# A two-layer decoder trunk: the first stage over six weight tiles, a third buffer for gated rows

### Which function is being tuned?

```python
def trunk_layer(h, ...):
    hn = rmsnorm(h, norm_mix)
    z = hn @ w_in                      # columns: u_a, glu_a, glu_b, sc_b, sc_c, sc_h
    ...
    g = glu_a * jax.nn.sigmoid(glu_b)  # the gated rows
    cb, new_conf = causal_dwconv(st_conf, g, conf_dw)      # depthwise, width 31
    cb = layernorm(cb + conf_dw_b, conf_ln_g, conf_ln_b)
    y_b = jax.nn.silu(cb) @ conf_pw + conf_pw_b
    ...                                # pooling mixer y_a, short convolution y_c
    h = h + jnp.concatenate([y_a, y_b, y_c], axis=-1) @ w_out
    ...                                # gated ConvFFN, per-layer embedding
```

### Which lines change?

`first_pairs` covers pairs 0, 1 and 2, six weight tiles, in another order. The transfers of x and of the weights follow each other by waits: the first weight waits for the third quarter of x's block 0, block 1 of x for weight tile 1, weight tile 3 for the third quarter of block 1, block 2 for weight tile 4. There are three buffers `Gb`, so `mix` waits for the copy of the pair three before it. Pair 0's copies are split between SyncE and ScalarE like the others. In layer 0 the convolutions and diagonals stand at later places, and the weight tiles 8, 9 and 10 wait until the copies of pairs 0, 1 and 2 have landed. In `pair`, the sampling and ScalarE's part of `conv` come after the gate.

```diff
-        Gb = lambda i: Ub(GB_O + i * (W // 2), W)
+        def Gb(l, j):
+            return Ub((GB_O, GB_O + W // 2, SC0_O if (l, j) == (0, 2) else 5 * (W // 2))[j % 3], W)
...
         def copied(l, j):
-            return [s_rep[2 * ALT[j]]] if (l, j) == (0, 0) else [s_rep[2 * ALT[j]], s_rep[2 * ALT[j] + 1]]
+            return [s_rep[2 * ALT[j]], s_rep[2 * ALT[j] + 1]]
...
         def conv_at(l, j, b):
-            at = {(2, 2): 0, (3, 0): 1, (3, 2): 2} if l == 0 else {(1, 2): 0, (2, 2): 1, (3, 2): 2}
-            return at.get((j, b), j - 1 if j > 3 and b == 2 else None)
+            at = {(3, 1): 0, (3, 2): 1, (4, 1): 2, (5, 0): 3, (5, 2): 4} if l == 0 else {(j + 1, 2): j for j in range(5)}
+            return at.get((j, b))
         def diag_at(l, j, b):
-            at = {(2, 0): 0, (2, 2): 1, (3, 1): 2} if l == 0 else {(1, 1): 0, (2, 1): 1, (3, 1): 2}
-            return at.get((j, b), j - 1 if j > 3 and b == 1 else None)
+            at = {(3, 0): 0, (3, 1): 1, (4, 0): 2, (4, 2): 3, (5, 1): 4} if l == 0 else {(j + 1, 1): j for j in range(5)}
+            return at.get((j, b))
...
             def first_pairs():              # TensorE
...
+                whole(0, 0)
+                norm(0)
+                whole(1, 0)
+                whole(2, 0)
+                for i in range(3):
+                    begin(i, 1)
                 for q in range(4):
                     for i in range(3):
-                        part(2, outs[i], i, q)
...
+                        part(1, outs[i, 1], i, q)
+                norm(1)
+                for i in range(3, 6):
+                    for b in range(2):
+                        whole(i, b)
+                whole(0, 2)
+                whole(1, 2)
+                norm(2)
+                for i in range(2, 6):
+                    whole(i, 2)
...
             def pair(l, j):                 # ScalarE
+                    sigmoid(l, j, b)
                     if conv_at(l, j, b) is not None:
                         conv(l, conv_at(l, j, b))
-                    sigmoid(l, j, b)
+                    if (l, j, b) == (0, 3, 1):
+                        send(0, 2)
...
                     sigmoid(0, 0, 2)        # ScalarE, end of the first stage
                     sigmoid(0, 1, 2)
+                    send(0, 0)
+                    sigmoid(0, 2, 2)
                     send(0, 1)
...
-                if j > 1:                   # VectorE, mix
-                    for half in copied(l, j - 2):
-                        v.wait_ge(*half.at(l, j - 2))
+                if j > 2:
+                    for half in copied(l, j - 3):
+                        v.wait_ge(*half.at(l, j - 3))
...
-                if i in (1, 4):             # GpSimd, load
-                    g.wait_ge(*s_hx[2 if i == 1 else 9].at())
+                if i in (0, 3):
+                    g.wait_ge(*s_hx[2 if i == 0 else 6].at())
+                if i in (8, 9, 10):
+                    for half in copied(0, i - 8):
+                        g.wait_ge(*half.at(0, i - 8))
...
-                    if (b, q) == (1, 0):    # SyncE, x
-                        s.wait_ge(*s_w[2].at(2))
+                    if b and q == 0:
+                        s.wait_ge(*(s_w[1].at(1) if b == 1 else s_w[4].at(4)))
```

More of the change, by code:

```diff
@@ L444, in first_pairs @@
             def first_pairs():
-                ws = [next(number) for _ in range(4)]
-                names = [("gb", 0), ("ga", 0), ("gb", 1), ("ga", 1)]
+                ws = [next(number) for _ in range(6)]
+                names = [(name, j) for j in range(3) for name in ("gb", "ga")]
                 def part(b, out, i, q):
@@ L461, in squares @@
                     chain(out[:, 0:hi - lo], range(4 * q, 4 * q + 4), lambda k: ones_t[:], lambda k: sq0(k, hi - lo), q == 0, (0, "ss", "x", b) if q == 3 else None)
-                for i in range(4):
-                    out = bank((0, *names[i], 0))
-                    for q in range(4):
[L466 to L470, removed]
@@ L471, in first_pairs @@
-                outs, so = [bank((0, *names[i], 1)) for i in range(4)], bank((0, "ss", "x", 1))
-                for q in range(4):
[L473 to L480, removed]
-                    for i in range(3):
-                        part(2, outs[i], i, q)
@@ L483, in first_pairs, with begin @@
[L483 to L492, removed]
+                outs = {}
+                def begin(i, b):
+                    outs[i, b] = bank((0, *names[i], b))
@@ new lines, in whole, with norm @@
+                def whole(i, b):
+                    begin(i, b)
+                    for q in range(4):
+                        part(b, outs[i, b], i, q)
+                def norm(b):
+                    so = bank((0, "ss", "x", b))
+                    for q in range(4):
+                        squares(b, so, q)
+                whole(0, 0)
[4 more added lines that the diff above has]
+                    begin(i, 1)
@@ L690, in _ @@
                     first_pairs()
-                for j in range(0 if l else 2, 6):
+                for j in range(0 if l else 3, 6):
                     pair(l, j)
@@ L736, in send @@
             def send(l, j):
-                g, rv, z = Gb(j % 2), rep(l, ALT[j]), 32 * l
+                g, rv, z = Gb(l, j), rep(l, ALT[j]), 32 * l
                 a.wait_ge(*v_gate.at(l, j, 2))
@@ L917, in _ @@
                     sigmoid(0, 0, 0)
+                    for q in range(4):
+                        squares(1, q)
+                    root(0, "x", 1, *zb(0, 1))
+                    sigmoid(0, 0, 1)
                     sigmoid(0, 1, 0)
[L919 to L925, removed]
+                    sigmoid(0, 1, 1)
+                    for q in range(3):
+                        squares(2, q)
+                    sigmoid(0, 2, 0)
+                    squares(2, 3)
+                    sigmoid(0, 2, 1)
+                    root(0, "x", 2, *zb(0, 2))
                     sigmoid(0, 0, 2)
                     sigmoid(0, 1, 2)
+                    send(0, 0)
+                    sigmoid(0, 2, 2)
                     send(0, 1)
-                for j in range(0 if l else 2, 6):
+                for j in range(0 if l else 3, 6):
                     pair(l, j)
@@ L974, in mix @@
                 v.wait_ge(*v_bank.at(l, "ga", j, b))
-                if j > 1:
-                    for half in copied(l, j - 2):
-                        v.wait_ge(*half.at(l, j - 2))
-                e.tensor_tensor(out=Gb(j % 2)[:, lo:hi], in0=ta(i, n), in1=tb(i, n), op=ALU.mult).then_inc(*v_gate.up(l, j, b))
+                if j > 2:
+                    for half in copied(l, j - 3):
+                        v.wait_ge(*half.at(l, j - 3))
+                e.tensor_tensor(out=Gb(l, j)[:, lo:hi], in0=ta(i, n), in1=tb(i, n), op=ALU.mult).then_inc(*v_gate.up(l, j, b))
                 gated[i] = (l, j, b)
@@ L1011, in pair @@
                 for b in range(3):
+                    gate(l, j, b)
+                    mix(l, j, b)
                     if conv_at(l, j, b) is not None:
                         sample(l, conv_at(l, j, b))
-                    gate(l, j, b)
-                    mix(l, j, b)
                     if diag_at(l, j, b) is not None:
@@ L1271, in _ @@
                         first_rows(0, q)
+                    first_rows(1, 0)
                     gate(0, 0, 0)
+                    first_rows(1, 1)
                     mix(0, 0, 0)
[L1274 to L1277, removed]
                     first_rows(1, 2)
                     first_rows(1, 3)
-                    first_rows(2, 0)
                     gate(0, 0, 1)
-                    first_rows(2, 1)
                     mix(0, 0, 1)
-                    gate(0, 1, 1)
-                    first_rows(2, 2)
-                    mix(0, 1, 1)
-                    first_rows(2, 3)
[L1288 to L1292, removed]
+                    for b in range(2):
+                        gate(0, 1, b)
+                        mix(0, 1, b)
+                    for q in range(3):
+                        first_rows(2, q)
+                    gate(0, 2, 0)
+                    mix(0, 2, 0)
+                    first_rows(2, 3)
+                    gate(0, 2, 1)
+                    mix(0, 2, 1)
+                    for j in range(3):
+                        gate(0, j, 2)
+                        mix(0, j, 2)
+                for j in range(0 if l else 3, 6):
                     pair(l, j)
@@ L1324, in load @@
                 l, n = divmod(i, len(TILES) // L)
-                if n in (12, 14, 16, 18, 21):
-                    mean_sums(l, {12: 1, 14: 2, 16: 3, 18: 4, 21: 5}[n])
+                if n in (14, 16, 17, 18, 21):
+                    mean_sums(l, {14: 1, 16: 2, 17: 3, 18: 4, 21: 5}[n])
                 if n == 21:
@@ L1455, in _, with send @@
             s = Lane(e)
-            def send(l, j, halves):
-                g, rv, z = Gb(j % 2), rep(l, ALT[j]), 32 * l
+            def send(l, j):
```

(15 more changed lines are left out.)

### What does the profiler show before the change?

How to read it: one execution, slowest core, us unless ns; L and a number is a source line. 1 busy time by engine, 2 the same in 40 slices (tenths; PEclk the granted TensorE clock), 3 DMA queues, 4 the chain that set the end, 5 groups by cost and what they waited for, 6 DMA issues and landing times.

```text
span 3047.5 us, 57467 instructions; the slowest of 8 cores (3042.3 to 3047.5 us)
## 1 busy us (share of the span) xinstructions
PE 2991.4 (98%) x20747; PEld 1944.3 (64%) x20747; DVE 1764.7 (58%) x3719; ACT 863.6 (28%) x1692; POOL 529.0 (17%) x751
## 2 busy tenths in 40 slices
PE   7899999999999999999999999999999999999997
PEld 4566666666666666666666666666666666666664
DVE  3475437656565656646545753665656565665656
ACT  4132123212121213316541412231213131331465
POOL 0130241100010100016322303301000000001531
PEclk9999999999999999999999999999999999999998
DMA  8644635644444444444355356346354544444443
GB/s 195 140 79 85 107 59 89 100 73 78 74 77 75 77 75 72 77 79 69 57 108 126 61 94 111 66 84 102 70 87 71 83 79 79 70 76 82 70 70 127
DMA packets 122565, 263.19 MB, mean 86 GB/s; under 512 B 36272, under 2 KB 64432, under 8 KB 122288
## 3 DMA queue, kind: packets, MB, share of 16 engines
q0 software_dynamic: 74112, 213.48, 42.5%
q1 hardware_dynamic: 43152, 39.06, 4.8%
q10 hardware_dynamic: 5024, 6.98, 0.9%
HBM read 449.11 MB, written 15.97 MB: 153 GB/s over the span
## 4 chain that ended last, share of the span: by engine, by line
PE 93%; DMA 2%; DVE 2%; issue 1%; ACT 1%; SPq 1%; POOL 0%; DVEq 0%; ACTq 0%; POOLq 0%
PE ps L406 85%; PE ps L601 7%; PE ps L507 1%; DMA wb<-w_up 1%; DMA h<-xT 1%; SPq L1464 1%; DMA U<-hc 0%; DMA wb<-w_in 0%; DVE h L1225 0%; DVE U L1056 0%; ACT L725 0%; ACT U L781 0%; PE ps L437 0%; DVE U L1239 0%; PE ps L430 0%
## 5 line engine op out<-in xcount | busy, mean ns | idle before, releaser
L406 PE MATMUL ps<-xa,wb 128*128 128x364 bf16 (+6 forms) x8736 | 1336.8, 315 | 21.4 <-DMA wb<-w_in 14.2
L406 PE MATMUL ps<-xb,wb 128*128 128x364 bf16 (+6 forms) x8736 | 1311.3, 312 | 2.2 <-DMA wb<-w_up 2.0
L406 PEld LDWEIGHTS ps<-xa,wb 128*128 128x128 bf16 x8736 | 852.9, 98 | 492.7 <-issue 30.2
L406 PEld LDWEIGHTS ps<-xb,wb 128*128 128x128 bf16 x8736 | 852.6, 98 | 449.9 <-issue 5.4
L1174 DVE SCALAR_TENSOR_TENSOR U<-ps,cstt,U 128x364 f32<-128x364 f32 (+3 forms) x1056 | 610.5, 578 | 227.5 <-ACT U L845 139.1
L845 ACT ACTIVATE U<-ps,cstt 128x364 f32<-128x364 f32 (+2 forms) x528 | 292.1, 553 | 1265.1 <-PE ps L406 1265.1
L1127 DVE TENSOR_TENSOR h<-ps,h 128x364 f32<-128x364 f32 (+4 forms) x672 | 350.0, 523 | 421.8 <-PE ps L406 273.2
L1336 POOL DMA_DIRECT2D wb<-w_up x176 | 93.6, 532 | 1045.9 <-PE ps L406 1045.9
L1405 POOL TENSOR_TENSOR U<-U 128x364 f32<-128x364 f32 (+4 forms) x231 | 198.5, 861 | 266.8 <-ACT U L827 243.5
L827 ACT ACTIVATE U<-h 128x364 bf16<-128x364 f32 (+4 forms) x270 | 133.8, 496 | 253.3 <-DVE h L1127 197.7
L1167 DVE COPY ps<-ps 128x2 f32<-128x2 f32 x296 | 49.8, 168 | 223.7 <-ACT U L845 223.6
(11 more groups left out here) (130 smaller groups left out, 1402.3 us busy)
## 6 DMA issues: line engine op xcount, KB each, us to landing
wb<-w_up POOLq DMA_DIRECT2D x176, 512.0 KB, 6.4
wb<-w_in POOLq DMA_DIRECT2D x68, 512.0 KB, 7.4
wb<-w_down POOLq DMA_DIRECT2D x64, 448.0 KB, 6.5
wb<-w_out POOLq DMA_DIRECT2D x32, 512.0 KB, 6.5
wb<-w_down POOLq DMA_DIRECT2D x32, 512.0 KB, 5.5
wb<-ple_gate POOLq DMA_DIRECT2D x32, 512.0 KB, 5.1
h<-xT SPq DMA_DIRECT2D x8, 728.0 KB, 13.1
yT<-h SPq DMA_DIRECT2D x8, 728.0 KB, 3.2
```

Of the source, the lines that this page charges most:

```text
L406: ins = e.matmul(out, lhsT=lhs(k), rhs=rhs(k), start=first and k == ks[0], stop=key is not None and k == ks[-1])
```

### How long did it take before?

| | |
|---|---|
| median of three runs | 3050.1 us |
| the profiled execution: its time / its span | 3049.07 us / 3047.5 us |
| TensorE busy | 2991.4 us (98%) |
| VectorE / ScalarE / GpSimd busy | 58% / 28% / 17% |
| chain that ended last | PE 93%, DMA 2%, DVE 2% |

### What was expected?

TensorE was taken as the bound, gapless outside the first hundred microseconds. About 11.3 us from the first convolution's wait and 4.5 us from the first stage made -16 us; less 2 us gave 3036 us, range 3026 to 3045.

### What happened to the run time?

New time over old: 0.9968, so close to no change.

The kernel with the whole change takes 3040.6 us, the median of seven runs, against 3050.1 us; the ratio is 0.9968, with a 95% interval from 0.9957 to 0.9979. The profiled execution took 3038.7 us; its spans by core run from 3032.6 to 3037.1 us, where before they ran from 3042.3 to 3047.5 us.

The account below looks back on a forecast made before the run.

Parts of the forecast that it names:

- the first stage: TensorE's first three pairs: x first, first weight near 18 us, six tiles; done near 75 us against 79.56, 4.5 us gained.
- the wait's worth: At the first convolution: 9.05 us waiting for diagonals, 0.78 us more lost, 1.5 us slower convolution; about 11.3 us.
- less 2 us: Taken off the gain because ScalarE issues sixteen copies before pair 3's sigmoid, on which the first diagonals hang.
- VectorE's wait of 16.32 us: Before pair 2, block 0's product: a gated buffer still being copied by 24 small transfers on one queue; said to hold TensorE.
- one more reserve: The first convolution comes 10 us of matmuls later, beside the third buffer that takes the wait away; no separate gain.
- the strongest danger: Late copies make weight tiles 8 to 10 and first convolution each stop TensorE 5 us or more; near 3057 us; slower 0.05.

### Why was the prediction right, and where it was not?

**The main cause.** The whole change is 0.32% faster (ratio 0.9968, 0.9957 to 0.9979), because TensorE no longer waits for the first convolutions of layer 0; it took the third buffer, the later places and the held-back weight tiles together. Before, it waited 8.4 to 9.3 us in front of the first of them on the eight cores, ran the next matmuls at a lower granted clock (0.83 between 80 and 100 us on core 6), and took 74.9 us on the mean from three pairs done to layer 0's first short-convolution products; after, it takes 66.3 us. That is 8.6 us of a gain of 9.7 us at the start of these products on the mean of the cores (152.96 to 143.24). A kernel with the old first stage and everything else of the change is at 0.9953 (0.9925 to 0.9980), by its medians at 0.9967: as fast, within the interval.

**Right: the total and the side.** The prediction was 3036 us in a range of 3026 to 3045; 3040.6 us was measured. Of a gain of 14 us some 9.5 came, and most of what is missing is the first stage, which was put at 4.5 us.

**Right: the wait's worth.** It was put at 9.05 + 0.78 + 1.5, about 11.3 us, less 2 us; 8.6 us was measured. New waits for the diagonals took the difference: on core 3 of the whole change 0.49 us in front of the third convolution and 0.75 us in front of the fourth; the third alone cost up to 2.2 us on core 7. The prediction had expected the loss at the first convolution, from the copies that ScalarE issues before a sigmoid; there the waits are at most 0.34 us, so that the 2 us fit is luck. It also put VectorE's wait of 16.32 us down to 24 copies. The buffer hung on the sixteen copies of pair 0, the last of them issued at 78.0 us and landed at 86.6 us; the other eight of that row are pair 1's, issued behind them. The price does not hang on it.

**Wrong: the first stage, 4.5 us.** The step that failed was that x first brings the first weight near 18 us and that from there six tiles give TensorE enough work, so that three pairs are done near 75 us. On cores 1, 2, 4 and 7 it came out so: TensorE started on the first weight at 18.4 to 19.0 us, three pairs were done at 73.6 to 74.3 us. On cores 0, 3, 5 and 6 it started at 21.2 to 21.8 us, stood 2.29 us in front of the last quarter of x's last block, and three pairs were done at 78.5 to 80.8 us. That wait is in part VectorE's fixed order: on core 3 the quarter had landed at 60.6 us, but VectorE did the gate and the mix of pair 2's first block from 60.17 us and converted it only from 61.96 us. An estimate from these rows is that some 1.3 of the 2.29 us are this order and the rest is x; it was not tried. The mean of the cores gained 1.1 us (78.1 to 76.9), where the six traces with the old first stage lie from 77.7 to 79.3, and the latest core went from 80.0 to 80.8 us. So the first stage adds nothing on the latest core.

**Why an earlier start would not have helped.** With the whole change but weight tile 0 fetched at once, TensorE starts at about 14 us, has three pairs done at 77.8 us on the mean instead of 76.9 us, and the kernel is at 0.9971 (0.9958 to 0.9984) of the kernel before. On core 6 it starts at 14.51 instead of 21.26 us, but its waits for quarters of x grow from 2.5 to 8.1 us, and the last quarter is converted at 63.6 instead of 61.4 us. Between these two orders only the place of the wait changed. The transfers are not full throughout: from 30 to 40 us their share is 0.76 on core 6, and 0.74 with the early weight. Whether an order that closes this gap is faster was not tried.

**Not seen: the buffer and the later places need each other.** The prediction gave the wait to the missing buffer and counted the later convolution as one more reserve. The third buffer alone gave 0.9998 (0.9987 to 1.0010): on core 5 the diagonals were written at 76 us, but TensorE still waited, on the eight cores 6.4 to 7.9 us, now for the copies themselves. The later places alone gave 1.0006 (0.9991 to 1.0021): VectorE still stood until the copies had landed, at 87.6 us on core 5, and TensorE waited 3.7 to 5.7 us for the diagonals at their later place. Each part left the other's limit within a few microseconds of the old one. With both, the first two waits were gone, and the kernel took 3044.3 and 3045.5 us against 3048.2 to 3050.9 us.

**Not seen: the weights behind the copies.** The prediction named this wait of weight tiles 8 to 10 as the strongest danger. It is some three fifths of the gain: by the medians on one chip the kernel with the old first stage and all the rest was 9.9 us faster than before, and without this wait 3.9 us. The kernel with old first stage, third buffer, later places and two queues, but without it, reached 0.9976 (0.9951 to 1.0001) and came to the first short-convolution products at 152.33 us on the latest core and 147.90 us on the mean; with the wait they came at 146.00 and 144.43 us, before the change at 155.30 and 152.96 us. Without it two weight tiles were issued around a 240 KB transfer of convolution state, which took 11.51 us (core 2); VectorE stood 9.81 us for it, the third diagonals were late, and TensorE waited 4.75 us and then needed 6.37 us instead of 3.77 for the convolution. With it four weight tiles went out 2.5 us after that transfer instead of two around it, and VectorE waited 3.06 us (core 7). All eight cores show it: VectorE waited 8.5 to 10.3 us without and 2.8 to 4.6 us with it. The copies landed later too without it (medians of 4.9 to 8.4 us on core 2 against 3.5 to 4.2 us on core 7), but it was the state transfer whose delay reached TensorE. The Trainium skill, "DMA: Bandwidth & Descriptors", section "Issuing engines are not separate DMA queues", says that transfers started by different engines run on the same 16 DMA engines and interleave. The traces agree in that the state transfer from SyncE's queue took 11.51 us between weights of GpSimd's queue and let VectorE go on after 4.62 us where they were issued behind it.

**What stays open.** Whether the copies on two queues are worth anything with the weights behind them was not tried; without that wait the same products came 0.6 us earlier on the mean of the cores (148.54 to 147.90), less than these single traces tell apart. Nor was the wait taken out of the whole change itself.

### What carries over to other kernels?

When a wait ends at one releaser, look at which other condition of the same instruction comes next before pricing its removal: here diagonals, copies and a state transfer came due within some microseconds of each other. The buffer alone and the later places alone gave nothing, both together some 4 us, and with the weights held back and two queues for the copies it was 10 us. Where an engine's order is fixed, a small transfer holds up all that is queued behind it, here the third diagonals behind a wait of 9.81 us, so bulk transfers that have slack are worth holding back until the small ones are on their way. A reordering of transfers can move a wait without shortening it, as in this first stage; read it on every core, since the slowest sets the time, and look whether the wait is for the transfer or for an engine that has other work first.

### What did the hardware show that was not expected?

Of each two neighbouring cores (0 and 1, 2 and 3, 4 and 5, 6 and 7) one is later than the other in its first stage, in both kernels. After the change TensorE started on the first weight at 21.4, 21.2, 21.8 and 21.3 us on cores 0, 3, 5 and 6, at 19.0, 18.4, 18.7 and 18.7 us on cores 1, 2, 4 and 7. Before, three pairs were done at 76.4 to 76.7 us on cores 0, 3, 4 and 7 and at 79.4 to 80.0 us on cores 1, 2, 5 and 6, so which of the two it is changes from trace to trace. The cause was not tried.

After the same wait of 2.29 us two cores went on differently. Two rows of stretches of the whole change (columns as in rows 3), core 3 first, then core 6:

```profile
60.00:70.00 10.00, 7.39 (x37) 4.05 (x37) 4.42 (x11) 3.18 (x8) 1.06 (x2) 0.83 0.31 58
...
60.00:70.00 10.00, 7.71 (x50) 4.71 (x49) 3.89 (x10) 3.92 (x8) 1.06 (x2) 1.00 0.50 95
```

Core 3 was granted 0.83 of the clock, part of the time at the lower of its two levels (1.2 and 2.4 GHz), and took 4.91 us for the next 20 matmuls; core 6 kept the full clock and took 3.24 us. Of the other two cores with this wait, core 0 was as core 3 (4.92 us) and core 5 as core 6 (3.24 us). Cores 0, 3 and 5 had stood 0.27 to 0.53 us just before, with four matmuls between, so that alone does not part them; the cause stays open.
